# Attention stage of a hybrid diffusion backbone: Fourier groups, adaLN slabs and gate-row pieces put at other units, and the second basis loads moved in GpSimd's program

### What is the reference?

```python
def _modulation(cvec, w_ada, b_ada):
    mod = jax.nn.silu(cvec) @ w_ada + b_ada          # adaLN: 12 slabs of 512 columns per layer
    return jnp.split(mod, 6, axis=-1)

def _attend(q, k, v):
...
        s = jnp.einsum('bqhgd,bkhd->bhgqk', qi, k, preferred_element_type=jnp.float32) * scale
        p = jax.nn.softmax(s, axis=-1).astype(v.dtype)
        return jnp.einsum('bhgqk,bkhd->bqhgd', p, v)
...
def _fourier(u):                                     # channels (64), then positions (256 or 1024)
    ug = u.reshape(B, T, F_GROUPS, F_GROUP_CH).astype(jnp.float32)
    y = jnp.fft.fft2(ug, axes=(1, 3), norm='ortho').real
...
def _mlstm_scan(q, k, v, li, lf, C0, n0, m0):        # b, mj: the gate rows
        b = jnp.cumsum(lfc, axis=1).swapaxes(1, 2)
...
        mj = jnp.maximum(inter, dmat.max(axis=-1))
...
    merged = g_a * (attn @ w_pa) + g_m * (hm @ w_pm) + g_f * (fo @ w_pf)
```

### Which lines change?

The second pair of the basis loads (`pool_dft(pool, l, 1)`) now stands ahead of the copies of `pool_gates(pool, l, 1)` in GpSimd's program. The groups 4 to 7 of the latent sums move from units 44 to 48 (layer 0) and 42 to 46 (layer 1) to units 48 to 52, transposes 2 and 3 from 51, 52 to 54, 55, and the adaLN slabs two to six units on. `GATE_AT` held the units 9, 11, 13, 15, 19, 21, 23, 25, 29, 31, 33, 35, 39, 41, 43, 45, 49, 51; its pieces from the fifth on now come two to eight units later. ScalarE's two functions for the gate rows come after unit 20, not 17. The work itself is the same.

```diff
@@ FILL
-    (22, "d1k", 0), (23, "d1k", 1), (25, "d1k", 2), (26, "d1k", 3), (28, "ada", 5)]
-FILL_Z = [(51, "tr", 2), (52, "tr", 3)]
+    (22, "d1k", 0), (23, "d1k", 1), (25, "d1k", 2), (26, "d1k", 3), (30, "ada", 5)]
+FILL_Z = [(48, "d1k", 4), (49, "d1k", 5), (51, "d1k", 6), (52, "d1k", 7), (54, "tr", 2), (55, "tr", 3)]
 FILL_E = [(NU, "tr", 4), (NU, "tr", 5)]
-FILL = [FILL_A + [(32, "ada", 6), (44, "d1k", 4), (45, "d1k", 5), (47, "d1k", 6), (48, "d1k", 7)] + FILL_Z
-        + [(56, "ada", 7), (62, "ada", 8), (68, "ada", 9), (75, "ada", 10)] + FILL_E,
-        FILL_A + [(42, "d1k", 4), (43, "d1k", 5), (45, "d1k", 6), (46, "d1k", 7)] + FILL_Z
-        + [(55, "ada", 6), (62, "ada", 7), (70, "ada", 8)] + FILL_E]
+FILL = [FILL_A + [(36, "ada", 6)] + FILL_Z + [(60, "ada", 7), (66, "ada", 8), (73, "ada", 9), (80, "ada", 10)] + FILL_E,
+        FILL_A + FILL_Z + [(60, "ada", 6), (68, "ada", 7), (76, "ada", 8)] + FILL_E]
...
-GATE_AT = {10 * (n // 4) + 9 + 2 * (n % 4): n for n in range(18)}
+GATE_AT = {u: n for n, u in enumerate((9, 11, 13, 15, 23, 25, 29, 31, 33, 35, 39, 41, 43, 45, 50, 53, 56, 59))}
...
@@ pool_program
             if l == 0:
                 self.pool_ada(pool, l, 6)
+            self.pool_dft(pool, l, 1)
             self.pool_gates(pool, l, 1)
-            self.pool_dft(pool, l, 1)
             for n in ((7, 8) if l == 0 else (6,)):
                 self.pool_ada(pool, l, n)
             self.pool_gates(pool, l, 2)
@@ act_attention
             exps(u)
-            if u == 17:
+            if u == 20:
```

### What does the profiler show before the change?

One profiled execution on the slowest core, in us unless ns is written; L12 is line 12 of the kernel. 1 busy time (PEld: TensorE's weight loads), 2 busy tenths in 40 slices (PEclk: granted clock), 3 DMA queues, 4 the chain that ended last, 5 costly groups with the idle time before them and its releaser, 6 DMA issues.

```text
span 1989.2 us, 29648 instructions; the slowest of 8 cores (1978.4 to 1989.2 us)
## 1 busy us (share of the span) xinstructions
PE 1721.9 (87%) x10840; PEld 853.0 (43%) x10840; DVE 788.6 (40%) x1177; ACT 689.7 (35%) x1034; POOL 363.0 (18%) x415
## 2 busy tenths in 40 slices
PE   5377487779999999999978848687899999999999
PEld 4143243554444444444434314355344444444454
DVE  1526574264444511211126657417444552121111
ACT  3633466632222711111135345573222262111111
POOL 2008302261111010000001830207111100100000
PEclk8589688879999999999989969778899999999999
DMA  9920429677654235334563041664663433342562
GB/s 217 213 58 2 64 44 124 93 95 159 75 47 55 33 43 64 43 35 43 61 110 114 3 64 23 91 91 66 152 82 32 50 52 43 50 57 30 65 92 59
DMA packets 230268, 143.80 MB, mean 72 GB/s; under 512 B 103536, under 2 KB 214000, under 8 KB 230128
## 3 DMA queue, kind: packets, MB, share of 16 engines
q0 software_dynamic: 194160, 99.53, 41.9%
q1 hardware_dynamic: 35968, 42.38, 7.0%
HBM read 219.91 MB, written 21.50 MB: 121 GB/s over the span
## 4 chain that ended last, share of the span: by engine, by line
PE 74%; DVE 9%; ACT 5%; issue 5%; DMA 4%; POOL 1%; another core or an unknown queue 1%; DVEq 0%; ACTq 0%; POOLq 0%
PE bank L1228 23%; PE bank L1167 13%; PE bank L1244 11%; PE bank L1176 4%; PE bank L1197 4%; DMA adab_u<-w_ada 2%; PE bank L916 2%; PE bank L902 2%; DMA wb_u<-c_dft1k 2%; DVE cvb_u L1674 1%; PE bank L809 1%; PE bank L964 1%; PE bank L811 1%; PE bank L1127 1%; PE bank L937 1%
## 5 line engine op out<-in xcount | busy, mean ns | idle before, releaser
L1228 PE MATMUL bank<-hT_u,wb_u 128*128 128x512 bf16 x2112 | 456.2, 379 | 0.0
L1228 PEld LDWEIGHTS bank<-hT_u,wb_u 128*128 128x128 bf16 x2112 | 206.3, 98 | 249.4 <-issue 0.7
L1167 PE MATMUL bank<-hT_u,wb_u 128*128 128x512 bf16 x1152 | 262.0, 385 | 4.1 <-DVEq L1537 4.1
L1244 PE MATMUL bank<-hid_u,wb_u 128*128 128x512 bf16 x1056 | 235.4, 379 | 0.0
L1989 DVE TENSOR_TENSOR hid_u<-bank,fsl_u 128x512 bf16<-128x512 f32 x132 | 90.9, 691 | 348.5 <-ACT fsl_u L1523 348.5
L1407 ACT ACTIVATE PT_u<-bank 128x1024 bf16<-128x1024 f32 x176 | 171.9, 1027 | 95.3 <-PE bank L902 92.5
L1523 ACT ACTIVATE fsl_u<-bank 128x512 bf16<-128x512 f32 x132 | 78.6, 597 | 354.8 <-PE bank L1228 354.0
L1503 ACT ACTIVATE sg_u<-bank 128x512 f32<-128x512 f32 x144 | 86.0, 597 | 260.6 <-PE bank L1167 260.6
L1167 PEld LDWEIGHTS bank<-hT_u,wb_u 128*128 128x128 bf16 x1152 | 113.8, 99 | 144.2 <-issue 11.7
L1244 PEld LDWEIGHTS bank<-hid_u,wb_u 128*128 128x128 bf16 x1056 | 103.2, 98 | 119.7
L598 POOL DMA_DIRECT2D wb_u<-w_f x44 | 38.5, 890 | 435.2 <-PE bank L1228 357.4
(11 more groups left out here) (197 smaller groups left out, 2148.8 us busy)
## 6 DMA issues: line engine op xcount, KB each, us to landing
wb_u<-w_f POOLq DMA_DIRECT2D x44, 512.0 KB, 9.1
wb_u<-w_ada POOLq DMA_DIRECT2D x20, 1024.0 KB, 16.1
xs<-xT_u SPq DMA_DIRECT2D x6, 2048.0 KB, 28.7
wb_u<-w_in POOLq DMA_DIRECT2D x48, 256.0 KB, 6.8
xT_u<-xs SPq DMA_DIRECT2D x6, 2048.0 KB, 18.0
wb_u<-w_f POOLq DMA_DIRECT2D x16, 704.0 KB, 9.9
wb_u<-c_dft1k POOLq DMA_DIRECT2D x8, 1024.0 KB, 15.8
xtmp_u<-xin SPq DMA_DIRECT2D x12, 512.0 KB, 8.6
```

Source lines behind the costliest of these rows:

```text
L1167: mm = pe.matmul(banks[(6 * i + gi) % 8][:], lhsT=gv[:, k, gi * 128:(gi + 1) * 128], rhs=self.hT[:, k, tok], start=(k == 0), stop=(k == 7))
L1228: mm = pe.matmul(banks[(2 * i + gv) % 8][:], lhsT=wv[:, k, c0:c0 + 128], rhs=self.hT[:, k, tok], start=(k == 0), stop=(k == 7))
L1244: mm = pe.matmul(banks[FBANK[g % 5]][:], lhsT=wv[:, k, :], rhs=self.hid[:, k, nt * 512:(nt + 1) * 512], start=(k == 0), stop=(k == 21))
```

### How long did it take before?

| what | value |
|---|---|
| median of 3 runs | 1995.13 us (1995.03 to 1998.36) |
| profiled execution, its own time | 1990.73 us |
| its span on the slowest core (cores 1978.4 to 1989.2) | 1989.2 us |
| busy share of the span: TensorE, VectorE, ScalarE, GpSimd | 87%, 40%, 35%, 18% |
| attention stage of layer 0 and of layer 1, about | 229 to 375 us, 1176 to 1333 us |
| TensorE's granted clock at 280 to 300, 307 to 323, 323 to 340 us | 0.91, 0.67, 1.00 |
| the same at 1230 to 1250, 1255 to 1273, 1273 to 1300 us | 0.83, 0.58, 0.82 |
| chain of waits: share of the span in DMA of `c_dft1k` | 1.7% |
| load of one `c_dft1k` slab (1024 KB), issue to landing, median | 15.8 us |
| exponential of one unit on ScalarE (L1407), mean | 1027 ns |

### What was expected?

In attention TensorE and ScalarE take turns, and both stand still while group 4 waits for the second basis slabs, on the path setting the end. Savings 16 + 4 + 4 - 4 = 20 us give 1975 us, range 1967 to 1986.

### What happened to the run time?

New time over old: 0.9877, so faster.

The changed kernel takes 1971.65 us (median; 1967.62 to 1972.12), the kernel before on the same chip 1995.13 us (median; 1995.03 to 1998.36). The ratio is 0.9877, with a 95% interval of 0.9864 to 0.9891: 1.2% faster, 24.5 us as 0.0123 x 1995.13; the two medians differ by 23.5 us. Some executions fall into a second, slower state, and every median, ratio and interval of this document leaves them out.

What follows compares the result with a forecast made beforehand.

Steps and rivals of the forecast that it cites:

- The wait taken off: Attention, both layers: TensorE's waits on the second pair of basis slabs vanish, 6.3 + 9.9 = 16 us gained.
- The landing: Layer 0 attention: loads issued at about 290 us land by 307 us, some 5 us before their users.
- The half clock behind the wait: Attention, first group after the wait: 3.57 us against 1.89 us; about 2 us a layer come back, 4 us.
- The scans ahead of unit 37: Attention: scans no longer right ahead of unit 37's normalisation, one wait 2.8 us; about 2 us a layer, 4 us gained.
- The later places and ScalarE's two functions: Attention: added waits of VectorE's pieces on groups at units 48 to 59, and ScalarE's functions shifted; 4 us lost.
- The sum: Whole kernel: 16 + 4 + 4 - 4 = 20 us gained, predicted time 1975 us.
- The two small terms of 4 us: Attention: 4 us gained from scans moved off unit 37's normalisation, 4 us lost to the later places.

### Why was the prediction right?

**The main cause.** The kernel became 24.5 us faster by the ratio of 0.9877 (medians 1995.13 and 1971.65 us), mainly because two loads of Fourier basis slabs are issued earlier in GpSimd's program. Before, they stood behind a copy of gate rows that waited for VectorE's scans, though their buffers were free some 16 us earlier; TensorE, and with it the whole row of attention units, waited for them in both layers. Swapping those two lines alone, with every place as before, measured 20.7 us (0.9896, 0.9877 to 0.9916). Everything else without the swap measured 3.2 us slower (1.0016, 1.0005 to 1.0028).

**The wait taken off, predicted as 16 us: right.** The prediction read the two waits of the slowest core, 6.3 and 9.9 us. Over the cores they were 6.8 and 8.6 us in the median, and zero in every kernel with the new order. The Trainium skill, "DMA: Bandwidth & Descriptors", section "Anatomy of one DMA — SWDGE (gpsimd) path", says that a semaphore wait is served by the issuing sequencer before a DMA is dispatched. The trace agrees: in the changed kernel GpSimd stood waiting for TensorE's group 3 and sent the loads out at 294.80 us, 0.7 us after that group. In the kernel before they went out at 306.11 us, right behind the 1.46 us copy that stood ahead of them in the program and began at 304.70 us, after 7.00 us of waiting.

**The landing, predicted by 307 us with some 5 us to spare: right in kind, with more to spare.** After the change the loads were issued from 294.80 us on, in an execution whose attention began 4.2 us later on this core. They landed at about 307 and 313 us, the second 18.6 us after the first issue where the prediction took 17, and the two groups that read them came at 321.17 and 323.57 us, 14 and 10 us behind the landings. With the swap alone, so at the old places, 11 and 6 us were left between landing and use in layer 0, so the swap needed no move of the users.

**The half clock behind the wait, predicted as 4 us: right in size with the swap alone, too much for the whole change.** TensorE's granted clock was 0.67 and 0.58 of 2.4 GHz in the stretches of the two waits, so much of them passed at its 1.2 GHz level, and the first group after the wait took 3.57 us against 1.89 us. With the swap alone TensorE's busy time in attention, for the same matmuls, fell by 1.9 and 3.1 us, 5.0 us in all. With the 15.4 us of waits that makes 20.4 us; the two stages became 19.1 us shorter and the kernel 20.7 us faster. With the whole change the busy time fell by 0.3 and 2.4 us only: the groups behind the loads ran at 1.89 us, but scores and values ahead of them ran at the lower level (granted 0.52 at 310 to 316 us). Nor did all of the half clock in the kernel before come from the wait: in layer 1 the clock stood at the lower level (granted 0.50) from 1253.0 us on, 5.5 us ahead of the wait, after TensorE had worked 0.69 us in 3. The Trainium skill, "TensorE: Matmul & The Clock Gate", section "Part 1: The HAM clock gate", describes a clock that falls to half when TensorE idles. These stretches before the change agree with it; a fall to the lower level behind 5.07 us of work in 6, in the changed kernel (last section), does not show such idling. The stretches of layer 1 before, the wait being the third:

```profile
1250.00:1253.00 3.00, 0.69 (x10) 0.30 (x8) 2.88 (x4) 2.09 (x3) 0.37 (x1) 0.99 0.00 0
1253.00:1258.50 5.50, 4.94 (x48) 2.74 (x48) 4.43 (x3) 3.43 (x4) 4.60 (x5) 0.50 0.16 17
1258.50:1266.40 7.90, 0.04 (x1) 0.03 (x1) 0.00 (x0) 0.66 (x1) 0.53 (x1) 0.50 1.11 154
```

The columns are the length, then busy time and instructions of TensorE, its weight loads, VectorE, ScalarE and GpSimd, the granted clock, the DMA share and GB/s.

**The scans ahead of unit 37, predicted as 4 us gained: wrong in sign.** The prediction took the moved scans off the normalisation of that unit and counted the 2.8 us that TensorE waited there. In the median of the cores the wait at that normalisation fell from 2.36 to 1.43 us in layer 0 and from 3.42 to 2.55 us in layer 1. But with the gate pieces and ScalarE's functions left at their places, beside the new order and the new groups, it was 1.02 and 2.50 us, so the moved pieces are not what shortened it. They came to lie in front of other normalisations: at that of unit 57 the wait rose from 1.1 and 0.6 us to 1.7 us in both layers, and stayed at 1.0 and 0.6 us where the pieces were not moved. In all, TensorE's waits on the normalisations (`atok`) rose from 7.2 to 8.8 us in layer 0 and from 9.1 to 9.9 us in layer 1; with the pieces and functions left at their places they were 7.0 and 8.1 us.

**The later places and ScalarE's two functions, predicted as 4 us lost: one part has the wrong sign.** Putting ScalarE's two functions after unit 20 instead of 17, together with the moved gate pieces, made the part of the stage ahead of the latent sums 1.5 us shorter in each layer (49.2 to 47.7 us): every kernel with that part shows 46.7 to 47.8 us there, every kernel without it 49.2 to 49.5 us. The trace points to ScalarE's functions: every kernel with them after unit 17 has a wait of TensorE for the exponentials of 2.9 to 3.0 us (median of the cores) at the scores of unit 20, and no kernel with them after unit 20 has it; one of 0.8 to 1.4 us at unit 23 stands in its place. On the slowest core in layer 0, before and then after:

```profile
274.25 0.61 PE L902 MATMUL bank<-qT_u,kT_u 64*128 64x512 bf16 x2 [2.91 <-ACT PT_u L1407]
...
281.63 0.61 PE L900 MATMUL bank<-qT_u,kT_u 64*128 64x512 bf16 x2 [1.88 <-ACT PT_u L1405]
```

Over the stage the waits for the exponentials fell from 9.3 to 6.0 us and from 10.5 to 7.3 us with the whole change, a gain that the prediction had as a loss. The loss was right only for the places without the swap, 3.2 us; beside the swap the rest of the change measured 3.8 us less than the swap alone, with intervals that overlap.

**The sum.** 16 + 4 from the loads was nearly exact (20.7 us measured alone). The two small terms of 4 us were meant to cancel, and their measured sum is a gain of some 4 us that the times do not resolve: both terms had a wrong sign and their errors nearly cancelled. That the total of 20 us came so close to the 24.5 us measured was luck as far as those two terms go.

**What stays open.** The swap and the new groups without the moved gate pieces measured 1967.4 us (0.9858, 0.9834 to 0.9881), a little better than the whole change. Whether that is real is not settled by so few runs; the trace gives the one reason above (shorter waits on `atok`) and, against it, 1.5 us a layer lost ahead of the latent sums.

### What carries over to other kernels?

In an engine's program that both computes and issues loads, look for a load that stands behind a wait which the load does not need: read when its buffer came free (here 290 us), when it was issued (306 us) and when its user stood waiting, and move the load up first. Moving the user later instead helps only if the load's issue does not move with it; here the later scans pushed the issue from 306 to 314 us, and the wait grew from 6.8 to 10.9 us in layer 0. Work of VectorE that is moved off one consumer lands in front of another, so count all its consumers before booking a gain.

### What was not expected of the hardware?

TensorE's clock fell to its 1.2 GHz level in layer 0 also with the basis wait gone. Windows of the slowest core after the change (length; busy time and instructions of TensorE, its weight loads, VectorE, ScalarE, GpSimd; granted clock; DMA share; GB/s):

```profile
292.00:298.00 6.00, 5.07 (x73) 2.83 (x72) 5.62 (x7) 4.02 (x5) 1.75 (x2) 1.00 0.14 12
298.00:302.00 4.00, 4.00 (x56) 2.29 (x52) 3.28 (x4) 3.62 (x4) 0.00 (x0) 0.59 1.07 112
302.00:310.00 8.00, 4.80 (x74) 2.87 (x72) 5.82 (x8) 4.52 (x6) 1.91 (x1) 0.71 1.10 154
310.00:316.00 6.00, 5.75 (x58) 3.14 (x58) 5.87 (x5) 4.88 (x6) 1.01 (x1) 0.52 0.39 64
316.00:321.00 5.00, 3.51 (x50) 1.91 (x47) 4.55 (x4) 5.00 (x6) 4.96 (x4) 1.00 0.02 1
```

And the timeline of TensorE there, values and an adaLN slab:

```profile
297.39 0.42 PE L914 MATMUL bank<-Vaug_u,PT_u 128*128 128x65 bf16 x8
297.64 0.94 PE L783 MATMUL bank<-scT_u,wb_u 128*128 128x2 bf16 x32
298.52 0.45 PE L900 MATMUL bank<-qT_u,kT_u 64*128 64x512 bf16 x2
298.90 0.62 PE L914 MATMUL bank<-Vaug_u,PT_u 128*128 128x65 bf16 x8
...
303.89 0.20 PE L914 MATMUL bank<-Vaug_u,PT_u 128*128 128x65 bf16 x1
306.52 0.54 PE L914 MATMUL bank<-Vaug_u,PT_u 128*128 128x65 bf16 x7 [2.43 <-issue]
```

At about 298.7 us the clock fell while TensorE had only short waits behind it (5.07 us of work in the 6 us before 298), and it fell again in the stop of 2.43 us; a group of values takes 0.62 us at the lower level and 0.42 us at the full one. That stop came in the middle of a group of eight matmuls, for nothing that the profile shows, while the DMA engines were full (a share of 1.10) with the basis slabs. Waits of TensorE for nothing that the profile shows came in layer 0 to 1.0 us in the median of the cores before, 1.8 us with the whole change, 2.5 us with the load order alone and 4.0 us with order and places of the groups; in layer 1 they fell, from 1.6 to 0.3 us with the whole change. Such waits, 1.6 us before and 5.4 us after on the slowest core of the profile, are one reason why that core gained 3.5 us in layer 0 (145.2 to 141.7 us), where the median core gained 7.8 us.

What these stops wait for was not tried, but the traces point somewhere. The DMA queues of that core from 304 to 307 us:

```profile
q0 software_dynamic: 463, 0.46, 106.7%
q8 instruction: 1, 0.02, 2.0%
```

One 16 KB packet of queue 8, of the kind "instruction", is under way from 304.1 to 305.1 us, within the stop and between the packets of the basis slabs. Over all cores of the six kernels, such a packet is under way during, or within half a microsecond of, every one of the 58 stops of this kind above 1 us in attention; for stretches of the same lengths laid at random it is so for about three in ten. That suits TensorE waiting for its own next instructions; no run here shows that cause.
